# Opening of a hybrid decoder block on eight cores: two modulation pairs summed by TensorE, two squares in other buffers, a low half moved

## The diff under test

The first two modulation pairs come as turned blocks `ada_t`, and TensorE sums each column of 128 channels from eight products of a 128x128 block with one column of `silu(c)`. Their sums lie in the second halves of `pX` and `pY`. The squares 4 and 5 go to `n_full` in place of `x_sq`. The third high half goes behind the second tile on ScalarE, and the queue of VectorE is ordered anew. `keep_clock(pB, 9)` becomes 6, and `keep_clock(pY, 14)` goes.

```diff
+MOD_PE = 2
...
+    squares = [x_sq[:, k] for k in range(4)] + [n_full[:, 0], n_full[:, 1], x_sq[:, 0], x_sq[:, 1]]
...
-            if k == 0:
+            if k < MOD_PE:
                 for n in range(2):
-                    sp.dma_start(ada_first[0][:, n], ada_pairs[0][:, n]).then_inc(s(f"row_loaded{KD * n}"), 16)
+                    sp.dma_start(ada_first[k][:, n], a["ada_t"][2 * k + n]).then_inc(s(f"row_loaded{KD * n + k}"), 16)
...
-        keep_clock(pB, 9)
+        mod_sums = [pX[:, HALF:HALF + 2], pY[:, HALF:HALF + 2]]
+
+        def modulation(k):
+
+            pe.wait_ge(s("cols_ready"), 2)
+            for n in range(2):
+                pe.wait_ge(s(f"row_loaded{KD * n + k}"), 16)
+                for kd in range(KD):
+                    ins = mm(mod_sums[k][:, n:n + 1], ada_first[k][:, n, kd * P:(kd + 1) * P], c_col[:, kd:kd + 1],
+                             start=(kd == 0), stop=(kd == KD - 1))
+            ins.then_inc(s("mod_summed"), 1)
+
+        modulation(0)
+        keep_clock(pB, 6)
...
-            if k == 1:
-                pe.wait_ge(s("w_split"), 3)
-            if k:
+            if k == 0:
+                modulation(1)
+            if k > 1:
                 split_products(LAGGED, k - 1)
             pe.wait_ge(s("h_ready"), k + 1)
             for name in STARTUP:
                 with_lo(name, k)
-            if k == 0:
-                keep_clock(pY, 14)
+            if k == 1:
+                pe.wait_ge(s("w_split"), 3)
+                split_products(LAGGED, 0)
...
+        act_(c_col, c_col, ACT.Silu).then_inc(s("cols_ready"), 1)
...
-            if k in (4, 6):
-                act.wait_ge(s("sum_used"), k // 2 - 1)
-            elif k in (5, 7):
-                act.wait_ge(s("sq_added"), k // 2 - 1)
+            if k == 6:
+                act.wait_ge(s("sum_used"), 1)
+            elif k == 7:
+                act.wait_ge(s("sq_added"), 1)
...
             if k == 0:
-                for i in range(3):
-                    high(i)
+                high(0)
+                high(1)
+            if k == 1:
+                high(2)
...
-        dve.wait_ge(s("row_loaded0"), 16)
-        d(ada(M_SH1, ada_first[0][:, 0, :]))
-        dve.wait_ge(s(f"row_loaded{KD}"), 16)
-        d(ada(M_SC1, ada_first[0][:, 1, :]))
+        def scales_of_sums(k, sums):
+
+            dve.wait_ge(s("mod_summed"), k + 1)
+            TT(mod[:, k:k + 1], sums[:, 0:1], col("adab", k), ADD)
+            STT(scale1[:, k:k + 1], sums[:, 1:2], sc_b1[:, k:k + 1], col("n1", k), ADD, MUL).then_inc(s("mod_ready"), 1)
+
         normed(0, 0)
-        w()
-        scales(0)
+        scales_of_sums(0, pX[:, HALF:HALF + 2])
         normed(0, 1)
         for i in range(2):
             low_part(i, 0, 1).then_inc(s("w_first"), 1)
         normed(1)
         lo(0)
-        modulation(1)
-        for i in range(2):
-            low_part(i, 1, KD).then_inc(s("w_split"), 1)
+        low_part(0, 1, KD).then_inc(s("w_split"), 1)
+        scales_of_sums(1, pY[:, HALF:HALF + 2])
+        low_part(1, 1, KD).then_inc(s("w_split"), 1)
+        normed(2)
+        lo(1)
         low(2)
-        for k in range(1, KD):
+        modulation(2)
+        for k in range(2, KD):
             if k < KD - 1:
                 normed(k + 1)
                 modulation(k + 1)
```

More of the change, by code:

```diff
@@ L88 @@
       ("qg", 1), ("kg", 1), ("conv", 3 * NT_FF), ("convb", NT_FF), ("lre", PAIRS), ("lim", PAIRS),
-      ("ldt", PAIRS), ("lam", 4), ("valid", KD), ("hvalid", HALO)]
+      ("ldt", PAIRS), ("lam", 4), ("c", KD), ("valid", KD), ("hvalid", HALO)]
 V, V_END = {}, 0
@@ L276, in build @@
     s_BC = con.new("s_BC", [P, 4, PAIRS, S5H])
+    c_col = cols[:, V["c"]:V["c"] + KD]
     l_re, l_im = cols[:, V["lre"]:V["lre"] + PAIRS], cols[:, V["lim"]:V["lim"] + PAIRS]
@@ L783, in _ @@
                 pe.wait_ge(s("sq_added"), n + 1 + hf * (n == KD // 2 - 1))
-                ins = mm(pY[:, hf * HALF:(hf + 1) * HALF], ones[:], x_sq[:, 2 * n % 4, hf * HALF:(hf + 1) * HALF],
+                ins = mm(pY[:, hf * HALF:(hf + 1) * HALF], ones[:], squares[2 * n][:, hf * HALF:(hf + 1) * HALF],
                          start=(n == 0), stop=(n == KD // 2 - 1))
@@ L787, in _ @@
                     ins.then_inc(s("ss_summed"), 1)
-            if n < 2:
+            if n == 0:
                 ins.then_inc(s("sum_used"), 1)
-        keep_clock(pB, 9)
+        mod_sums = [pX[:, HALF:HALF + 2], pY[:, HALF:HALF + 2]]
[9 more added lines that the diff above has]
+        keep_clock(pB, 6)
         def z(i):
@@ L1169, in _ @@
                     act.wait_ge(s(f"x_in{n}"), 16)
-            if k in (4, 6):
-                act.wait_ge(s("sum_used"), k // 2 - 1)
-            elif k in (5, 7):
-                act.wait_ge(s("sq_added"), k // 2 - 1)
+            if k == 6:
+                act.wait_ge(s("sum_used"), 1)
+            elif k == 7:
+                act.wait_ge(s("sq_added"), 1)
             halves = ((0, HALF), (HALF, T)) if k == KD - 1 else ((0, T),)
             for t0, t1 in halves:
-                act_(x_sq[:, k % 4, t0:t1], xT[:, k, t0:t1], ACT.Square).then_inc(s("sq_ready"), 1)
+                act_(squares[k][:, t0:t1], xT[:, k, t0:t1], ACT.Square).then_inc(s("sq_ready"), 1)
             if k == 1:
@@ L1475, in down_weights @@
         def down_weights(k):
-            ada_loads = 1 if k % DOWN <= KD else 0
+            ada_loads = 1 if k % DOWN < KD + MOD_PE else 0
             act.wait_ge(s(f"row_loaded{k % DOWN}"), 16 * (k // DOWN + 1 + ada_loads))
@@ L1585, in add_squares @@
         def add_squares(n):
-            buf = 2 * n % 4
+            total, other = squares[2 * n], squares[2 * n + 1]
             for hf in range(2 if n == KD // 2 - 1 else 1):
@@ L1590, in add_squares @@
                 dve.wait_ge(s("sq_ready"), 2 * n + 2 + hf)
-                TT(x_sq[:, buf, c], x_sq[:, buf, c], x_sq[:, buf + 1, c], ADD).then_inc(s("sq_added"), 1)
+                TT(total[:, c], total[:, c], other[:, c], ADD).then_inc(s("sq_added"), 1)
         L = Lp
@@ L2187 @@
                    vec(np.tile(np.asarray(diff_k_norm_g[0]), 2)), vec(np.asarray(ffn_conv_w[0]).reshape(-1)),
-                   vec(ffn_conv_b[0]), pair_rows(s5_lambda_re[0]), pair_rows(s5_lambda_im[0]), pair_rows(log_dt), lam]
+                   vec(ffn_conv_b[0]), pair_rows(s5_lambda_re[0]), pair_rows(s5_lambda_im[0]), pair_rows(log_dt), lam,
+                   vec(np.asarray(c)[0])]
     i = np.arange(P)
@@ L2203 @@
         "ada": np.ascontiguousarray(np.asarray(ada_w[0]).T.reshape(48, P, D)),
+        "ada_t": np.ascontiguousarray(np.stack([np.asarray(ada_w[0])[:, P * n:P * n + P] for k in range(MOD_PE) for n in (M_SH1 + k, M_SC1 + k)]
+                                               ).reshape(2 * MOD_PE, KD, P, P).transpose(0, 2, 1, 3).reshape(2 * MOD_PE, P, D)),
         "w_in": col_tiles(w_all),
```

## The computation

```python
c_act = jax.nn.silu(c)                                  # c: (1, 1024)
mod = (c_act @ ada_w[l] + ada_b[l])[:, None, :]         # ada_w: (1024, 6144)
sh1, sc1, gt1, sh2, sc2, gt2 = jnp.split(mod, 6, axis=-1)

h = rms_norm(x, norm1_g[l]) * (1.0 + sc1) + sh1         # x: (1, 1024, 1024)
proj = h @ w_in[l]
...
```

## Where the time went without the edit

| | us |
|---|---|
| time, median of 3 runs (lowest to highest) | 567.79 (567.57 to 568.17) |
| the profiled execution: its own time | 570.06 |
| the profiled execution: span of its slowest core, core 6 | 568.2 |
| spans of the other cores | 561.9 to 565.9 |
| PE busy | 550.9 (97%) |
| DVE busy | 380.7 (67%) |
| ACT busy | 227.0 (40%) |
| mean granted clock of core 6, and of core 5 (span 563.5) | 0.993 and 1.0 |

### Profiler output for the unedited kernel

How to read it: one execution, slowest core, us unless ns; L and a number is a source line. 1 busy time by engine, 2 the same in 40 slices (tenths; PEclk the granted TensorE clock), 3 DMA queues, 4 the chain that set the end, 5 groups by cost and what they waited for, 6 DMA issues and landing times.

```text
span 568.2 us, 9401 instructions; the slowest of 8 cores (561.9 to 568.2 us)
## 1 busy us (share of the span) xinstructions
PE 550.9 (97%) x3664; PEld 470.6 (83%) x3664; DVE 380.7 (67%) x930; ACT 227.0 (40%) x370; POOL 67.2 (12%) x126
## 2 busy tenths in 40 slices
PE   8779999998999999999999999999999999999996
PEld 6457888887888887687777778899999999999884
DVE  5789947997795839788784977853033176555783
ACT  4755523531251125354345442423212354333661
POOL 2000000000021100320011101210100013222200
PEclk9997999999999999999999999999999999999999
DMA  8997242733356463553451136876899999999981
GB/s 231 316 330 230 75 134 89 203 131 112 112 130 194 138 183 90 170 129 111 163 181 48 48 112 195 271 233 208 224 287 313 282 284 329 330 323 328 284 305 37
DMA packets 33150, 112.13 MB, mean 197 GB/s; under 512 B 3729, under 2 KB 6609, under 8 KB 32722
## 3 DMA queue, kind: packets, MB, share of 16 engines
q1 hardware_dynamic: 24562, 87.27, 48.8%
q0 software_dynamic: 6848, 22.71, 13.4%
q10 hardware_dynamic: 1696, 1.55, 1.1%
HBM read 107.44 MB, written 2.90 MB: 194 GB/s over the span
## 4 chain that ended last, share of the span: by engine, by line
PE 79%; DVE 9%; DMA 7%; ACT 1%; issue 1%; SPq 1%; DVEq 0%; ACTq 0%
PE pB L700 19%; PE pA L748 12%; PE pB L748 10%; PE pA L700 7%; PE pX L1147 5%; PE pY L748 4%; DMA ada_place<-in_ada 4%; DMA ada_ring<-in_ada 3%; PE pB L762 2%; PE pA L762 2%; PE pY L700 2%; PE pX L700 2%; DVE ada_ring L1635 1%; PE pX L990 1%; PE pA L834 1%
## 5 line engine op out<-in xcount | busy, mean ns | idle before, releaser
L700 PE MATMUL pB<-h_hi,w_lo 128*128 128x512 f32 x208 | 63.6, 393 | 0.0
L700 PE MATMUL pB<-h_hi,w_hi 128*128 128x512 f32 x176 | 59.4, 419 | 0.0
L700 PE MATMUL pB<-h_lo,w_hi 128*128 128x512 f32 x176 | 55.0, 394 | 0.0
L1635 DVE CUSTOM_DVE_ANT_0 ada_ring<-ada_ring,c_bc 128x1024 f32<-128x1024 f32 x34 | 40.2, 1218 | 14.7 <-DMA ada_ring<-in_ada 14.2
L700 PEld LDWEIGHTS pB<-h_hi,w_lo 128*128 128x128 f32 x208 | 39.2, 189 | 8.7
L748 PE MATMUL pA<-h_q,w_raw 128*128 128x130 f32 x320 | 39.9, 277 | 0.1
L700 PEld LDWEIGHTS pB<-h_hi,w_hi 128*128 128x128 f32 x176 | 31.1, 190 | 10.4 <-issue 5.2
L700 PEld LDWEIGHTS pB<-h_lo,w_hi 128*128 128x128 f32 x176 | 33.3, 189 | 7.4
L748 PEld LDWEIGHTS pA<-h_q,w_raw 128*128 128x128 f32 x320 | 37.5, 190 | 2.1 <-issue 1.6
L636 POOL DMA_DIRECT2D ada_ring<-in_ada x16 | 11.5, 721 | 172.3 <-DVE mod_raw L1635 133.6
L2105 DVE TENSOR_TENSOR down_lo<-down_raw,down_hi 128x1024 fp32r<-128x1024 f32 x22 | 26.5, 1236 | 2.6 <-ACT down_hi L1481 2.5
(11 more groups left out here) (470 smaller groups left out, 1172.6 us busy)
## 6 DMA issues: line engine op xcount, KB each, us to landing
w_raw<-in_w_in SPq DMA_DIRECT2D x52, 512.0 KB, 5.3
w_raw<-in_w_up SPq DMA_DIRECT2D x44, 512.0 KB, 8.6
ada_ring<-in_ada POOLq DMA_DIRECT2D x16, 1024.0 KB, 6.7
down_raw<-in_w_down SPq DMA_DIRECT2D x22, 512.0 KB, 8.5
ada_place<-in_ada SPq DMA_DIRECT2D x6, 1024.0 KB, 24.2
w_raw<-in_w_branch SPq DMA_DIRECT2D x12, 512.0 KB, 6.1
w_raw<-in_w_out SPq DMA_DIRECT2D x8, 512.0 KB, 7.8
xT<-in_x SPq DMA_DIRECT2D x3, 1024.0 KB, 10.1
```

What stands on the lines that cost most here:

```text
L700: ins = mm(dst[:, hf * HALF:(hf + 1) * HALF], w[:, k, :], h[:, k, hf * HALF:(hf + 1) * HALF], start=start, stop=stop)
L1635: return v.tensor_tensor_reduce(out=tile, in0=tile, in1=c_bc[:], scale=1.0, scalar=0.0, op0=MUL, op1=ADD, accum_out=mod_raw[:, n:n + 1])
```

## On the chip

The kernel needs nearly the same time, 0.41% more.

The changed kernel takes 570.08 us (median), the kernel before 567.98 us over the same series; the ratio is 1.0041 with a 95% interval of 1.0029 to 1.0052. The change makes the kernel slower, by about 2.3 us. Every ratio here, and every mean over several executions, leaves out the slow executions that either kernel has (593.71 us in one of the changed kernel, with a granted clock near 0.95 on two cores), while the two medians take them in.

A forecast was written before the change was run, and what follows sets the result against it. In the opening, TensorE has work only when VectorE and ScalarE hand over the next tile of `h`. From 567.8 us, 1.1 for the earlier third tile and 0.5 for a possibly absent clock drop gave 566.2 us, range 563.8 to 568.4.

The forecast's parts named there:

- The size of the sums: Pair 0's sums on TensorE, behind the squares: 16 small products at 0.12 us each, about 2 us.
- Slack absorbs: At the first tile: pair 0's sums make it some 0.4 us later, which slack takes up.
- Only the second half of pair 1's products follows its landing: On TensorE after pair 1 lands: about 1 us of products; second tile's high part about 0.8 us earlier than 34.40.
- The clock: At the third tile, behind a hole of about 2.5 us: drop to 0.50 comes again; without it, up to 2.7 us more won.
- a fall at pair 1 and again at the third tile: Strongest way to no gain or a loss: two low stretches cost 1.5 us more than is won, 568.5 us; chance of slower 0.15.
- The order of VectorE's and ScalarE's queues: Up to the third tile: pair 2 reduced from about 38.8, third tile started at 42.7, a gain of about 1.1 us.

## Review

### Why the prediction was wrong

The measured outcome is a kernel slower by 0.41%, about 2.3 us; the forecast was 1.6 us faster. The main cause is that pair 0's sums stand on TensorE ahead of the first tile, and that pair 1's sums then stand in the same queue behind that late tile. With both pairs back on VectorE and the rest of the change kept, the ratio to the kernel before was 0.9989; with pair 0 alone on TensorE 1.0015, with pair 1 alone 0.9981, with both 1.0041. The mean span of the eight cores tells it more sharply: 563.8 us with neither pair on TensorE, 565.3 with pair 0 alone, 563.1 with pair 1 alone, 566.1 with both (and 564.1 before, in both later series). Together they cost 2.3 us, where the single effects add up to 0.8. The other 1.5 us need both at once, and the traces show the second set of sums queued behind a tile that the first set made late and slow.

In what follows the time of the first and second tile is the start of its high part on ScalarE, that of the third and fourth the start of TensorE's first product with it, in the mean of the eight cores of one execution. The hole is TensorE's idle time ahead of a tile's products.

The sum by the core means of the traces: the second tile 3.8 us later, minus 1.3 us that the new order gives back up to the third tile, minus 0.6 us since no core has the low clock behind the hole at the third tile any more, makes the fourth tile 1.9 us later; another 0.6 us comes behind the opening, and the mean span is 2.5 us longer. Over all compared executions the mean span is only 2.0 us longer, so the last part may belong to these two.

Step by step:

- **The size of the sums: failed.** The prediction took 16 products at 0.12 us each, about 2 us, from a group of filler products, shown as 18 in 2.17 us. That group is nine instructions, two records each. One product costs 0.24 us in the filler and 0.227 in the sums; the sums took 3.63 us at full clock, 4.3 to 4.8 where it fell. The Trainium skill, "TensorE: Matmul & The Clock Gate", section "LDWEIGHTS (loading the stationary operand)", gives the time of a weight load in ns as its columns divided by 1.2, which makes an estimate of 107 ns for 128 columns; the trace is close to that, with 113 ns for each record.
- **"Slack absorbs" the later first tile: failed.** The prediction let the first tile come 0.4 us later at no cost. Its high part came 1.4 us later, not 0.4. The slack was the wait of VectorE for pair 1, 1.6 us on core 6 before; a VectorE late with the first tile's low part used it up, and with pair 1 on TensorE too the queue left none.
- **"Only the second half of pair 1's products follows its landing": failed, and worst.** TensorE goes through its queue in order, so all 32 records came behind the first tile's high products, at 32.6 us in the mean, with no wait for the load. When the first tile is on time (pair 1 alone on TensorE) they start at 29.5 in the mean. The second tile was forecast 0.8 us earlier and came 3.8 us later.
- **The clock: seen as a risk, at the wrong place and size.** The prediction kept it for the hole ahead of the third tile and named a fall at pair 1 and again at the third tile as the way to a loss, 568.5 us. (Its sum for that does not come out: 1.5 us more than is won is 569.3 from the 567.8 before, and even 568.5 lay outside its range.) The clock fell at the first sums or within about 2 us behind them, on all eight cores, and on seven again while the second sums ran. Held at full clock by the same products 128 columns wide, the second tile came 1.9 us earlier: half of its lateness. Of the 2.0 us of longer mean span 1.5 stayed, so by this measure the clock is the smaller part of the loss. The expected fall at the third tile came on no core; the hole there had shrunk to 0.24 us on the slowest core.
- **The order of VectorE's and ScalarE's queues: right.** The prediction let the third tile follow the second sooner. Forecast from the second tile's high part (33.6) to TensorE's first product of the third (42.7) were 9.1 us; the changed kernel took 8.9 in the core means, the kernel with both pairs on VectorE 8.9, the kernel before 10.2. In the time of the whole kernel the gain stays unresolved: 0.9989 with an interval of 0.9968 to 1.0010 for the order without the sums.

Two things stay open. Behind the opening TensorE waits for VectorE's `s_Yp` tile on five cores of the changed kernel, 0.4 to 1.9 us, and on three before, 0.2 to 1.5; that would fit the 0.6 us, but no run took it apart. And the sums 128 columns wide, 1.9 us better at the second tile, came to 1.0033 against 1.0041, which their intervals do not tell apart. The wait for `s_Yp`, on core 7 after (line waited at, releaser, us, times, longest):

```profile
PE pX L925 <- DVE s_Yp L1920: 1.6, 1, 1.6
```

### What to carry to other kernels

What it costs to move a reduction from an idle-looking engine to the bounding one depends here on where it stands in that engine's queue: ahead of the first tile, 3.6 us more of it made every later tile of the opening 3.4 to 3.8 us later; behind a punctual first tile the same 3.6 us cost nothing that was measured. Count instructions from the code before dividing a group's time by its xcount, as one float32 product shows as two records. And try each of two like moves alone: here, against the kernel with neither and in the mean span of the cores, one gained 0.7 us, the other cost 1.5, and both together cost 2.3.

### What the runs showed of the hardware

The granted clock fell under a TensorE without a gap. On core 4 of the changed kernel TensorE summed the squares to 22.2 us and then ran one-column products to 26.7, busy 2.00 of every 2 us from 20 us on, and its windows read:

```profile
20.00:22.00 2.00, 2.00 (x6) 0.84 (x5) 0.98 (x2) 1.90 (x4) 0.00 (x0) 1.00 1.03 358
22.00:24.00 2.00, 2.00 (x18) 1.76 (x17) 0.69 (x1) 1.94 (x4) 0.03 (x1) 1.00 1.00 346
24.00:26.00 2.00, 2.00 (x15) 2.00 (x15) 0.00 (x0) 0.24 (x1) 0.55 (x2) 0.71 1.02 356
26.00:28.00 2.00, 2.00 (x11) 2.00 (x10) 1.25 (x6) 0.93 (x2) 0.00 (x0) 0.50 1.04 330
```

It went from 1.00 (2.4 GHz) to 0.50 (1.2 GHz) while the sums ran. With the same products 128 columns wide, 3.73 instead of 3.63 us long, no core fell between 24 and 42 us. With pair 1 alone on TensorE the clock fell under the one-column products on some cores and held on others. A busy PE in the page of the profile is therefore no sign that the clock will hold. The sums themselves lose less at half clock than full-width work does: 4.3 to 4.8 us where part of them ran low, against 3.63 in the changed kernel, while a pair of 512-column products went from 0.62 to 1.05 us.

The page "TensorE: Matmul & The Clock Gate" of the Trainium skill, section "What's actually happening", says that the clock is throttled by default and that activity releases the throttle, with 1.2 and 2.4 GHz as the two states. The two levels seen here, 0.50 and 1.00, agree. The fall itself came on core 4 while the profile showed TensorE busy.
